# Two sets of block buffers and transposes one step ahead in the SSM gating stage of a hybrid encoder layer

## The diff under test

`ys`, `yg` and `zsl` get two buffers each. The body of a block is cut into three functions: `s_A` (load of `zsl`, transposes of `U`, copies to `ys`, GELU), `s_T` (the transposes of one step and the copy to `ygT`) and `s_M` (its matmuls, tanh and gating). `s_A` of block b+1 is listed ahead of the steps of block b, and `s_T` of step j+1 ahead of `s_M` of step j. The operations themselves, their shapes and their number stay.

```diff
-        ys = sbt(nc, st, "ys", [128, 8, 512], F32); bys = Buf()
-        yg = sbt(nc, st, "yg", [128, 8, 512], BF16); byg = Buf()
-        zsl = sbt(nc, st, "zsl", [128, 8, 512], BF16); bzsl = Buf()
+        ys = [sbt(nc, st, "ys%d" % i, [128, 8, 512], F32) for i in range(2)]; bys = [Buf(), Buf()]
+        yg = [sbt(nc, st, "yg%d" % i, [128, 8, 512], BF16) for i in range(2)]; byg = [Buf(), Buf()]
+        zsl = [sbt(nc, st, "zsl%d" % i, [128, 8, 512], BF16) for i in range(2)]; bzsl = [Buf(), Buf()]
...
-        for blk in range(4):
-            k.dma("sync", lambda e, blk=blk: e.dma_start(out=zsl[:].rearrange("p a b -> p (a b)"), in_=dr["zs_d"][blk]),
-                  writes=[bzsl])
+        def s_A(blk):
+            b2 = blk % 2
+            k.dma("sync", lambda e: e.dma_start(out=zsl[b2][:].rearrange("p a b -> p (a b)"), in_=dr["zs_d"][blk]),
+                  writes=[bzsl[b2]])
...
+        def s_T(blk, j):
+            b2 = blk % 2
+            q = j % 2
+            pb = nextps()
+            pT = PS[pb][:].bitcast(BF16).rearrange("p (a b) -> p a b", a=8)
+            for kt in range(4):
+                k.op("tensor", lambda e, kt=kt: e.transpose(
+                    out=pT[:, kt, :], in_=yg[b2][:, j, kt * 128:(kt + 1) * 128], identity=ident[:]),
+                    reads=[byg[b2], bident], writes=[bPS[pb]], sig=(kt == 3))
+            CP("vector", ygT[q][:], pT[:, 0:4, :], [bPS[pb]], [bygT[q]])
+
+        def s_M(blk, j):
+            b2 = blk % 2
             mb = blk % 2
+            q = j % 2
+            pb = nextps()
+            for kt in range(4):
+                MM(PS[pb][:], ygT[q][:, kt, :], wglu[:, kt, :], kt == 0, False, [bygT[q], bwglu], [bPS[pb]], False)
+            MM(PS[pb][:], ones[:], bglu[:], False, True, [bones, bbglu], [bPS[pb]], True)
+            ACT(sgl[q][:], PS[pb][:], AF.Tanh, [bPS[pb]], [bsgl[q]], scale=0.5)
+            k.op("vector", lambda e: e.scalar_tensor_tensor(
+                out=t1[q][:], in0=yg[b2][:, j, :], scalar=0.25, in1=zsl[b2][:, j, :], op0=ALU.mult, op1=ALU.mult),
+                [byg[b2], bzsl[b2]], [bt1[q]])
+            k.op("vector", lambda e: e.scalar_tensor_tensor(
+                out=mixs[mb][:, j, :], in0=sgl[q][:], scalar=1.0, in1=t1[q][:], op0=ALU.add, op1=ALU.mult),
+                [bt1[q], bsgl[q]], [bmixs[mb]])
+            if j == 7:
+                k.dma("sync", lambda e: e.dma_start(out=mdv[blk][:, :, 0:512], in_=mixs[mb][:]), reads=[bmixs[mb]])
+
+        s_A(0)
+        for blk in range(4):
+            if blk + 1 < 4:
+                s_A(blk + 1)
+            s_T(blk, 0)
             for j in range(8):
...
+                if j + 1 < 8:
+                    s_T(blk, j + 1)
+                s_M(blk, j)
```

More of the change, by code:

```diff
@@ L612, in pass_S @@
                     g = g4 * 8 + gg
-                    k.op("tensor", lambda e, pT=pT, gg=gg, g=g, blk=blk: e.transpose(
+                    k.op("tensor", lambda e, pT=pT, gg=gg, g=g: e.transpose(
                         out=pT[:, gg, :, :].rearrange("p j h -> p (j h)"), in_=U[:, g, blk * 128:(blk + 1) * 128],
                         identity=ident[:]), reads=bUblk + [bident], writes=[bPS[pb]], sig=(gg == 7))
-                ACT(ys[:, :, g4 * 128:(g4 + 1) * 128].rearrange("p j (g h) -> p j g h", h=16),
-                    pT.rearrange("p g j h -> p j g h"), AF.Copy, [bPS[pb]], [bys])
+                ACT(ys[b2][:, :, g4 * 128:(g4 + 1) * 128].rearrange("p j (g h) -> p j g h", h=16),
+                    pT.rearrange("p g j h -> p j g h"), AF.Copy, [bPS[pb]], [bys[b2]])
@@ L618, in pass_S @@
             for half in range(2):
-                ACT(yg[:, half * 4:(half + 1) * 4, :], ys[:, half * 4:(half + 1) * 4, :], AF.Gelu_apprx_tanh,
-                    [bys], [byg])
-            mb = blk % 2
-            for j in range(8):
[L623 to L641, removed]
@@ L642, in pass_S @@
-            k.dma("sync", lambda e, blk=blk, mb=mb: e.dma_start(out=mdv[blk][:, :, 0:512], in_=mixs[mb][:]),
-                  reads=[bmixs[mb]])
+                ACT(yg[b2][:, half * 4:(half + 1) * 4, :], ys[b2][:, half * 4:(half + 1) * 4, :], AF.Gelu_apprx_tanh,
+                    [bys[b2]], [byg[b2]])
+        def s_T(blk, j):
[8 more added lines that the diff above has]
+            CP("vector", ygT[q][:], pT[:, 0:4, :], [bPS[pb]], [bygT[q]])
```

## What the kernel has to compute

```python
    hn = rms_norm(h, norm_pre[i])
    proj = hn @ w_in[i]
    u_s, z_s, q, k, v, z_n = jnp.split(proj, splits, axis=-1)
    y_s = s5_bidirectional(u_s, ...)
    # the stage that the change touches:
    y_s = jax.nn.gelu(y_s.astype(hn.dtype))
    y_s = y_s * jax.nn.sigmoid(y_s @ w_glu[i] + b_glu[i])   # w_glu is 512x512
    y_s = y_s * jax.nn.silu(z_s)
    # after it:
    y_n = neighborhood_attention_2d(q, k, v, na_rpb[i]) * jax.nn.silu(z_n)
    mix = jnp.concatenate([y_s, y_n], axis=-1) @ w_out[i]
    h = h + rms_norm(mix, norm_post[i])
    ...
```

## Where the time went without the edit

| what | value |
|---|---|
| time, median of 3 (lowest to highest) | 2711.1 us (2709.94 to 2731.64) |
| profiled execution: time, span of its slowest core | 2711.49 us, 2709.9 us |
| busy over the span: PE, DVE, ACT | 1489.2, 1423.7, 1042.3 us |
| largest share of the chain that ended last | PE ps L691 (matmuls of the last pass), 19% |
| granted clock by fortieths of the span, the last pass (tenths of full speed) | 5 to 8 |
| first instruction of the gating pass, its last store issued | 1303.68 us, 1491.03 us |
| one step on DVE: copy to `ygT`, `t1`, `mixs` | 0.419, 0.682, 0.693 us |

### One profiled run, no edit

One profiled execution on the slowest core, in us unless ns is written; L12 is line 12 of the kernel. 1 busy time (PEld: TensorE's weight loads), 2 busy tenths in 40 slices (PEclk: granted clock), 3 DMA queues, 4 the chain that ended last, 5 costly groups with the idle time before them and its releaser, 6 DMA issues. The chain is left out here.

```text
span 2709.9 us, 36805 instructions; the slowest of 8 cores (2696.3 to 2709.9 us)
## 1 busy us (share of the span) xinstructions
PE 1489.2 (55%) x11040; PEld 852.1 (31%) x11040; DVE 1423.7 (53%) x2645; ACT 1042.3 (38%) x1939; POOL 183.5 (7%) x435
## 2 busy tenths in 40 slices
PE   3788400048100155555555088787878787877524
PEld 2444200047000144444211044344344444443212
DVE  3765588989677444444222044545454455455323
ACT  5655100035023322222222145546555555455332
POOL 2211000000000000000000410001000000000110
PEclk9999755579555566666555588787878788888656
DMA  6442100000000000000110951212111111111230
GB/s 171 156 140 95 52 16 0 0 1 2 1 0 1 16 1 1 1 1 1 27 59 31 165 136 36 72 38 73 55 57 53 57 55 63 40 48 49 50 48 24
DMA packets 59371, 128.37 MB, mean 47 GB/s; under 512 B 20400, under 2 KB 37296, under 8 KB 53808
## 3 DMA queue, kind: packets, MB, share of 16 engines
q1 hardware_dynamic: 29968, 93.75, 10.4%
q0 software_dynamic: 29216, 32.28, 5.9%
HBM read 115.30 MB, written 25.17 MB: 52 GB/s over the span
## 5 line engine op out<-in xcount | busy, mean ns | idle before, releaser
L204 PE MATMUL ps<-sb_CfS,sb_MMb 128*128 128x128 bf16 x448 | 52.3, 284 | 398.3 <-DVE sb_MMb L189 398.3
L685 ACT ACTIVATE sb_PT<-ps 128x512 bf16<-128x512 f32 x496 | 212.8, 440 | 103.3 <-PE ps L691 77.5
L682 DVE TENSOR_TENSOR sb_PT<-sb_PT,sb_tab 128x640 bf16<-128x640 bf16 (+1 forms) x256 | 121.7, 484 | 167.9 <-ACT sb_PT L685 167.3
L691 PE MATMUL ps<-sb_QT,sb_KT 64*128 64x128 bf16 x1264 | 145.5, 256 | 108.2 <-ACT sb_PT L685 93.6
L691 PE MATMUL ps<-sb_wgate,sb_h1T 128*128 128x512 bf16 x512 | 166.6, 497 | 17.8 <-ACT sb_PT L685 16.8
L204 PEld LDWEIGHTS ps<-sb_CfS,sb_MMb 128*128 128x128 bf16 x448 | 38.5, 126 | 406.4 <-issue 406.4
L691 PEld LDWEIGHTS ps<-sb_QT,sb_KT 64*128 64x128 bf16 x1264 | 89.8, 109 | 170.6 <-issue 163.3
L204 PE MATMUL ps<-sb_CpS,sb_BnS 128*128 128x128 bf16 x64 | 7.1, 310 | 244.6 <-DVE sb_CpS L189 244.6
L691 PE MATMUL ps<-sb_hnTg,sb_wq 128*128 128x512 bf16 (+1 forms) x544 | 126.7, 395 | 16.4 <-ACT sb_PT L685 16.4
L685 ACT ACTIVATE sb_h1b<-sb_h 128x512 bf16<-128x512 f32 (+1 forms) x96 | 74.1, 772 | 154.6 <-DVE sb_s L682 148.0
L691 PE MATMUL ps<-sb_V,sb_PT 128*128 128x65 bf16 x1264 | 97.3, 216 | 57.8 <-DVE sb_PT L682 54.8
(11 more groups left out here) (187 smaller groups left out, 3429.1 us busy)
## 6 DMA issues: line engine op xcount, KB each, us to landing
sb_xin<-x_all SPq DMA_DIRECT2D x32, 1024.0 KB, 5.4
sb_xinN<-x_all SPq DMA_DIRECT2D x34, 512.0 KB, 4.7
sb_xr<-x_all SPq DMA_DIRECT2D x32, 512.0 KB, 3.5
out<-sb_et POOLq DMA_DIRECT2D x32, 512.0 KB, 3.0
zs_d<-sb_zst SPq DMA_DIRECT2D x4, 1024.0 KB, 4.9
sb_zsl<-zs_d SPq DMA_DIRECT2D x4, 1024.0 KB, 7.3
mix_d<-sb_mixs SPq DMA_DIRECT2D x4, 1024.0 KB, 5.7
sb_wq<-w_in POOLq DMA_DIRECT2D x32, 128.0 KB, 15.1
```

Source lines behind the costliest of these rows:

```text
L204: k.op("tensor", lambda e: e.matmul(out, lhsT=lhsT, rhs=rhs, start=start, stop=stop), rd, wr, sig=sig)
L682: k.op(eng, lambda e: e.tensor_tensor(out=out, in0=a, in1=b, op=op), rd, wr)
L685: k.op("scalar", lambda e: e.activation(out=out, in_=in_, func=func, **kw), rd, wr)
L691: k.op("tensor", lambda e: e.matmul(out, lhsT=lhsT, rhs=rhs, start=start, stop=stop), rd, wr, sig=sig)
```

## A guess before measuring

A loop of waits, no engine, was taken to bound the gating pass (187 us). Blocks of 36, 28, 28 and 23.5 us plus 3 give 119, 68 saved; full clock 95; a mix, 79 saved, gives 2632 us, between 2613 and 2647.

## Measured

Run time went down by 3.2%.

| | before | after |
|---|---|---|
| time, median of 10 each (lowest to highest) | 2715.07 us (2708.94 to 2742.46) | 2634.3 us (2620.95 to 2658.59) |
| ratio after to before, 95% interval | | 0.9684 [0.9641, 0.9727] |
| gating pass, first load issued to last store issued, core 1 | 187.3 us | 99.7 us |
| the same, all eight cores | 187.3 to 187.4 us | 99.6 to 101.9 us |
| granted clock in it, core 1 | 0.53 | 0.81 |

The ratio is that of the means of the fast executions (2720.2 and 2634.3 us), in which no die is held far behind the other at a lower clock, and not that of the medians, which would give 0.970. It stands for 2715.07 x (1 - 0.9684) = 85.8 us, and the gating pass alone lost 87.6 us: the gain lies in the pass that was changed. The profiled execution shows less on its slowest core, core 5 of die 1 (span 2641.1 us).

A forecast was written before the change was run, and what follows sets the result against it.

The forecast's parts named there:

- a loop of waits: Gating pass, 187 us: copy to ygT waits for the previous step's gating, tanh and matmuls; PE idles 1.75 us per step.
- Both waits: Gating pass: 2.09 us from tanh to next matmuls each step, 9.55 us at each block's head; both leave the path.
- A step at half clock: Gating pass step after the change: matmuls and transposes alone, 2.33 + 0.61 = 2.94 us, instead of about 4.7 us.
- A step at full clock: Gating pass step after the change: DVE sets it at about 1.75 us (0.42 + 0.68 + 0.69), the pass about 92 us.
- One wait: Next block's s_A stands on ACT ahead of this block's first tanh; step 2 starts only 11.6 us into the block.
- the term left open: PE's clock in the gating pass: 68 us saved at the old clock, 95 at full clock; a mix expected, 79 saved.
- The rival on the slower side: Last pass: lower clock after the busier gating pass, a quarter more on its L691 matmuls, kernel 2772 us; chance of slower 0.01.
- The passes meet at barriers: Between passes of the kernel: all of the gating pass's saving, 68 us at the old clock, shows in the kernel time.

## Looking back

### Why the prediction was right, and where its sizes were off

The prediction said that the gating pass was held by a loop of waits and not by an engine, that the change takes the loop off the path, and that the kernel would take 2632 us, between 2613 and 2647. It took 2634.3 us (median), and the ratio to the time before is 0.9684 with an interval from 0.9641 to 0.9727. That it came within 3 us of the forecast is partly luck: the pass lost 87.6 us where 79 were forecast, and single times of the kernel lie between 2621 and 2659 us.

The main cause is the place of the transposes in the order of the engines. Before, the copy that a step's matmuls wait for stood on VectorE behind the gating of the step before, and so behind that step's tanh and matmuls; TensorE idled 1.75 us in every step of 4.69 us. Listed one step ahead, the copy is done before it is needed. With that part alone, and one set of block buffers, the pass fell from 187.3 to 110.0 us, 77.4 of the 87.6 us that the whole change took from it. By an estimate from the step lengths, 32 steps that fall from 4.69 to 2.78 us at half clock make 61 of these 77 us; the rest goes with the clock, which rose once the gaps were gone.

- Both waits, the one in each step and the one at the head of each block, were to go off the path: shown, with unequal weight. Overlapping the blocks alone took 11.5 us and left a step at 4.69 us. The two parts add up to within 1.3 us of the whole.
- A step at half clock was put at 2.94 us; it is 2.78. The term took 0.61 us for four transposes, the busy time that the trace gives them; but instructions of TensorE overlap, and the matmuls behind them start 0.40 us after the transposes do. A step's length is read from start to start, not as a sum of durations.
- A step at full clock was put at 1.75 us, set by VectorE's three operations, whose durations (0.42, 0.68, 0.69) add up to 1.79; it is 1.8. The size was right, the reason nearly: these operations too overlap, one round of them takes 1.62 us from start to end, and VectorE then waits about 0.2 us for the tanh.
- One wait was said to remain: the next block's copies and GELU ahead of this block's first tanh, so that the third step of a block could start only 11.6 us after the block began. It starts after 11.2 to 11.4 us, with TensorE idle for 5 us.
- The clock was the term left open: 68 us saved if it stays at half, 95 if it is full throughout, 79 taken. The pass saved 87.6 us at a mean clock of 0.81. This mixture was mis-sized by about 9 us: in the last block and most of the one before it the clock was full. What kept it from more is mainly the remaining wait: with filler, matmuls whose result nobody reads, put into it the pass took 92.9 us at a clock of 0.92, and 92 had been forecast for the full clock.
- That the clock follows from the order, and isn't the cause by itself, is shown by the old order with TensorE kept busy by such filler: clock 0.93, and the pass still 154.7 us, because the loop of waits closes in each step of 3.42 us.
- The rival on the slower side, a lower clock in the last pass after a busier gating pass, did not come about: on die 0 the last pass took 1208.0 and 1205.9 us on two cores, 1204.9 and 1212.1 us before, at a clock of 0.77 to 0.78 in both kernels. Two cores of die 1 did run it at 0.74 to 0.75, in 1223.8 and 1229.2 us; but with the transposes ahead alone, which leaves the gating pass about as busy, all four cores of that die took 1205.9 to 1209.2 us. Why the two were slower stays open.
- The passes meet at barriers, so a gain inside one was to show in full: it does, 87.6 us in the pass and 85.8 by the ratio.

The granted clock was 0.53, near its lower level of 1.2 GHz, while TensorE idled 1.75 us in each step, and 1.00, its upper level of 2.4 GHz, in the last block of the changed kernel, where TensorE idled about half a microsecond or less between steps. The Trainium skill, "TensorE: Matmul & The Clock Gate", Part 1 (The HAM clock gate), says that the throttled state is the default and that activity releases it; this case's traces agree, with 0.53 before, 0.81 after and 0.92 to 0.93 with filler.

### What to carry to other kernels

Where engines work through lists in order, look for a short operation that feeds the next step but stands behind the end of this one; listing it one step ahead needs a second tile buffer, which was there already, and here it gave 77 of 88 us. Read the gain from start-to-start times at both clocks, since the order without gaps also raised TensorE's clock here (0.53 to 0.81), and check what the prefetch of the next block now stands in front of. Test such a change part by part: the extra block buffers brought 10 us, and in the kernel's total time those could not be seen apart.

### What was not expected of the hardware

One idle gap of 5 us on TensorE was followed by different lengths at half clock: in block 1 the steps from 2 into 6 (blocks and steps counted from 0) ran at half clock with hardly a gap between them (1.91 us for four matmuls from step to step), in block 2 the clock was back during step 3 (1.86, then 1.31, then 1.02 us). The pass is therefore no sum of fixed block times: 25.6 and 22.7 us for two blocks with the same work. Filler matmuls in the gaps, 4.91 us of work that nobody reads in each of blocks 1 and 2 and 1.70 us in block 0, made the pass 6.8 us shorter.

Transposes went along with a rise of the clock as well. With the blocks overlapped but the steps in their old order, four matmuls took 1.87 us on core 1 up to 1396.27; 32 transposes followed in 3.52 us without a gap, and the next four matmuls took 1.02 us. One wait of 5.2 us later they were back at 1.87 us.
